# Three small changes in a decoder layer on eight cores: the last output block in two column halves, one ones-matmul per FFN norm in the second half, five accumulator banks in the last cross-attention block

### What is the reference?

```python
def rms_norm(x, g):
    xf = x.astype(jnp.float32)
    y = xf * lax.rsqrt(jnp.mean(xf * xf, axis=-1, keepdims=True) + EPS)
    return (y * g.astype(jnp.float32)).astype(x.dtype)

def swiglu_ffn(hn, w_gate_up, w_down):
    g, u = jnp.split(hn @ w_gate_up, 2, axis=-1)
    return (jax.nn.silu(g) * u) @ w_down

    h = h + parallel_mixer(rms_norm(h, ...), ...)
    h = h + memory_cross_attention(rms_norm(h, ...), ...)   # ends with @ w_co: 512 -> 1024
    h = h + swiglu_ffn(rms_norm(h, ...), w_gate_up, w_down) # 1024 -> 2 x 2816 -> 1024
```

### Which lines change?

`C_units` takes banks 0, 1, 2, 4, 5 in turn for the last block. The norms of the blocks 2 and 3 ahead of the FFN go through a new function, `rms_one`, which adds up the eight squares in f32 on VectorE and GpSimd and makes one matmul with ones where there were four. The last unit of the down projection (block 3, column group 7) becomes two units of 256 columns, in two banks, stored by SyncE's queue and by ScalarE's.

```diff
+        rsg = [view(Z + 16 * KB, 512, F32), view(162 * KB, 512, F32)]
...
+        def rms_one(src, srckey, dst, dstkey, gcol0, bank):
+
+            sq, sc = [], []
+            A, B_, C_, E_ = [rsf[0], rsg[1], rsf[1], rsg[0]]
+            on_act, on_pool = [0, 2, 4, 6, 7], [1, 3, 5]
+
+            def act_sq(n):
+                kc = on_act[n]
+                if n == 0:
+                    ACT(A, src(kc), AF.Square, [srckey(kc)], [("rsf", 0)] + old_one[0])
+                else:
+                    ACT(B_, src(kc), AF.Square, [srckey(kc)], [("rsg", 1)] + old_one[1])
+                    TT("dve", A, A, B_, ALU.add, [("rsf", 0), ("rsg", 1)], [("rsf", 0)])
+
+            def pool_sq(n):
+                kc = on_pool[n]
+                if n == 0:
+                    TT("pool", C_, src(kc), src(kc), ALU.mult, [srckey(kc)], [("rsf", 1)] + old_one[2])
+                else:
+                    TT("pool", E_, src(kc), src(kc), ALU.mult, [srckey(kc)], [("rsg", 0)] + old_one[3])
+                    TT("pool", C_, C_, E_, ALU.add, [("rsf", 1), ("rsg", 0)], [("rsf", 1)])
...
+            def m_():
+                TT("dve", rsq[0], A, C_, ALU.add, [("rsf", 0), ("rsf", 1)], [("rsq", 0)] + old_rsq)
+                MM(psb[bank], ones, rsq[0], True, True, [("rsq", 0), "ones"], [("ps", bank)])
...
+            return sq + [m_, g_] + sc
...
-                bank = ubank()
+                bank = ubank() if tb < 3 else (0, 1, 2, 4, 5)[oc % 5]
...
         def F_steps(tb, bank):
             t2 = tb % 2
+            if tb >= 2:
+                return rms_one(lambda kc: hv(kc, tb), lambda kc: ("hT", kc, tb),
...
                     bank = 4 + on % 2
+                    if half == 1 and oc == 7 and t2 == 1:
+                        for j in range(2):
+                            bk = 4 + (on + j) % 2
+                            for f in range(22):
+                                MM(psb[bk][:, 0:256], wdn[wi][:, f * 256 + ol * 128: f * 256 + ol * 128 + 128],
+                                   actv[f][:, t2 * 512 + j * 256:t2 * 512 + (j + 1) * 256], f == 0, f == 21,
+                                   [("wdn", wi), ("actT", f, t2)], [("ps", bk)])
+                            o_ = ost[(on + j) % 3][:, 0:256]
+                            c0 = j * 256
+                            TT("dve", o_, psb[bk][:, 0:256], hv(oc, tb)[:, c0:c0 + 256], ALU.add, [("ps", bk), ("hT", oc, tb)],
+                               [("ost", (on + j) % 3)])
+                            final_ops.append(DMA("sp" if j == 0 else "act", outT_v[:, oc, tb * 512 + c0:tb * 512 + c0 + 256], o_,
+                                                 [("ost", (on + j) % 3)], ()))
+                        continue
```

More of the change, by code:

```diff
@@ L930, in build_program @@
         old_rsf = [old_rsq, over([("sqb", i) for i in range(2)] + [("dst", i) for i in range(2)])]
+        old_one = [old_rsq, over([("sg", 1)]), over([("sqb", i) for i in range(2)]), over([("sg", 0)])]
         old_rsd = over(["cosT"])
@@ L972, in rms_steps, with f, h_, g_ @@
             return [f for k in range(4) for f in (sq[k], mm[k])] + [g_] + sc
+        def rms_one(src, srckey, dst, dstkey, gcol0, bank):
[16 more added lines that the diff above has]
+                    TT("pool", C_, C_, E_, ALU.add, [("rsf", 1), ("rsg", 0)], [("rsf", 1)])
+            for n in range(5):
+                def f(n=n):
+                    act_sq(n)
+                    if n < 3:
+                        pool_sq(n)
+                sq.append(f)
+            def m_():
+                TT("dve", rsq[0], A, C_, ALU.add, [("rsf", 0), ("rsf", 1)], [("rsq", 0)] + old_rsq)
+                MM(psb[bank], ones, rsq[0], True, True, [("rsq", 0), "ones"], [("ps", bank)])
+            for kc in range(8):
+                def h_(kc=kc):
+                    STT(dst(kc), src(kc), col(gcol0 + kc), rsd, ALU.mult, ALU.mult,
+                        [srckey(kc), "rsd", "cols"], [dstkey(kc)])
+                sc.append(h_)
+            def g_():
+                d = rsd
+                ACT(d, psb[bank], AF.Ln, [("ps", bank), "eps"], ["rsd"] + old_rsd, bias=col(C_EPS), scale=1.0 / D)
+                ACT(d, d, AF.Exp, ["rsd"], ["rsd"], scale=-0.5)
+            return sq + [m_, g_] + sc
         ub = {"n": 0}
@@ L1007, in F_steps @@
             t2 = tb % 2
+            if tb >= 2:
+                return rms_one(lambda kc: hv(kc, tb), lambda kc: ("hT", kc, tb),
+                               lambda kc: hnh[:, kc * 1024 + t2 * 512: kc * 1024 + t2 * 512 + 512],
+                               lambda kc: ("hnh", kc, t2), C_FFN, bank)
             return rms_steps(lambda kc: hv(kc, tb), lambda kc: ("hT", kc, tb),
@@ L1192, in do_gu @@
                     sg = sgb[n % 2]
-                    ACT(sg, psb[gb], AF.Silu, [("ps", gb)], [("sg", n % 2)] + over([("rd", 1)] + [("pt", i) for i in range(4)] + stage1_small))
+                    ACT(sg, psb[gb], AF.Silu, [("ps", gb)], [("sg", n % 2)] + over([("rsg", 0), ("rsg", 1), ("rd", 1)] + [("pt", i) for i in range(4)] + stage1_small))
                     TT("dve", actv[f][:, t2 * 512:(t2 + 1) * 512], sg, psb[ubk], ALU.mult,
```

### What does the profiler show before the change?

One profiled execution on the slowest core, in us unless ns is written; L12 is line 12 of the kernel. 1 busy time (PEld: TensorE's weight loads), 2 busy tenths in 40 slices (PEclk: granted clock), 3 DMA queues, 4 the chain that ended last, 5 costly groups with the idle time before them and its releaser, 6 DMA issues.

```text
span 976.7 us, 16597 instructions; the slowest of 8 cores (970.0 to 976.7 us)
## 1 busy us (share of the span) xinstructions
PE 942.8 (97%) x5604; PEld 467.3 (48%) x5604; DVE 443.2 (45%) x942; ACT 397.7 (41%) x753; POOL 171.9 (18%) x253
## 2 busy tenths in 40 slices
PE   3999999999998999999999999999999999999998
PEld 1555454555566764444434444444444444444443
DVE  3667846666855658666893111112431111111111
ACT  3667576666578973467861111111201111111000
POOL 1444433333420021211200000010210000010000
PEclk9999999999999999999999999999999999999999
DMA  9999642423449898000502345573592543457551
GB/s 226 143 226 301 119 79 69 98 55 80 92 98 213 232 248 189 1 1 1 87 1 42 62 71 87 87 108 85 109 176 62 86 66 65 86 84 121 116 122 54
DMA packets 67666, 103.77 MB, mean 106 GB/s; under 512 B 27904, under 2 KB 39296, under 8 KB 65408
## 3 DMA queue, kind: packets, MB, share of 16 engines
q0 software_dynamic: 28496, 50.96, 33.5%
q1 hardware_dynamic: 38944, 51.63, 17.9%
q10 hardware_dynamic: 144, 0.13, 0.0%
HBM read 141.08 MB, written 12.58 MB: 157 GB/s over the span
## 4 chain that ended last, share of the span: by engine, by line
PE 94%; DMA 2%; DVE 2%; issue 1%; ACT 1%; POOL 0%; DVEq 0%; ACTq 0%; POOLq 0%
PE psall L313 92%; PE psall L316 2%; DMA arena<-xt 2%; ACT arena L324 1%; DVE arena L331 1%; DVE arena L342 1%; DVE arena L346 0%; POOL arena L359 0%; DVE arena L336 0%; DVEq L209 0%; DVE arena L338 0%; ACTq L209 0%; DVE arena L353 0%; POOLq L256 0%
## 5 line engine op out<-in xcount | busy, mean ns | idle before, releaser
L313 PE MATMUL psall<-arena 128*128 128x512 bf16 (+5 forms) x5284 | 932.6, 336 | 29.9 <-DMA arena<-xt 16.4
L313 PEld LDWEIGHTS psall<-arena 128*128 128x128 bf16 x5284 | 447.4, 99 | 492.3 <-issue 58.6
L324 ACT ACTIVATE arena<-psall 128x512 bf16<-128x512 f32 (+4 forms) x350 | 226.6, 670 | 314.4 <-PE psall L313 290.5
L331 POOL TENSOR_TENSOR arena<-arena 128x256 f32<-128x256 bf16 (+5 forms) x192 | 125.5, 665 | 321.2 <-DVE arena L331 150.6
L324 ACT ACTIVATE arena<-arena 128x512 f32<-128x512 f32 (+6 forms) x306 | 129.0, 439 | 99.6 <-DVE arena L331 60.8
L331 DVE TENSOR_TENSOR arena<-arena,psall 128x512 bf16<-128x512 f32 x88 | 60.5, 687 | 238.9 <-PE psall L313 235.1
L331 DVE TENSOR_TENSOR arena<-psall,arena 128x512 f32<-128x512 f32 (+1 forms) x128 | 86.6, 687 | 145.8 <-PE psall L313 140.8
L342 DVE SCALAR_TENSOR_TENSOR arena<-psall,arena 128x128 bf16<-128x128 f32 (+1 forms) x358 | 107.1, 360 | 42.3 <-ACT arena L324 27.5
L331 DVE TENSOR_TENSOR arena<-arena 128x1024 bf16<-128x1024 bf16 (+3 forms) x86 | 58.8, 686 | 35.3 <-ACT arena L324 24.7
L346 DVE TENSOR_REDUCE arena<-arena 128x4 f32<-128x512 bf16 x80 | 53.9, 680 | 34.6 <-ACT arena L324 34.1
L362 POOL DMA_DIRECT2D arena<-w_gu_t x22 | 16.5, 752 | 289.9 <-PE psall L313 289.9
(11 more groups left out here) (15 smaller groups left out, 18.1 us busy)
## 6 DMA issues: line engine op xcount, KB each, us to landing
arena<-w_gu_t POOLq DMA_DIRECT2D x22, 1024.0 KB, 8.8
arena<-w_in_t SPq DMA_DIRECT2D x12, 1024.0 KB, 10.6
arena<-w_d_t POOLq DMA_DIRECT2D x8, 1408.0 KB, 17.7
arena<-xr SPq DMA_DIRECT2D x4, 2048.0 KB, 12.2
outT<-arena SPq DMA_DIRECT2D x32, 256.0 KB, 3.4
arena<-xs SPq DMA_DIRECT2D x14, 512.0 KB, 3.9
arena<-xt POOLq DMA_DIRECT2D x5, 1024.0 KB, 12.7
v_scr<-arena SPq DMA_DIRECT2D x32, 128.0 KB, 6.0
```

Of the source, the lines that this page charges most:

```text
L313: P.op("pe", lambda e: e.matmul(out, lhsT=lhsT, rhs=rhs, start=start, stop=stop), r, w, max(0.056, 0.003 + size(out) / 2400))
L324: P.op("act", lambda e: e.activation(out=out, in_=in_, func=func, **kw), r, w, 0.18 + 0.00085 * size(out))
L331: P.op(eng, lambda e: e.tensor_tensor(out=out, in0=in0, in1=in1, op=op), r, w, dcost(eng, size(out), per))
```

### How fast was the old version?

| what | value |
|---|---|
| median of 3 runs | 980.38 us |
| the runs | 980.38, 1018.49, 977.66 us |
| profiled execution, its own time | 978.07 us |
| its span, slowest core (core 1) | 976.7 us |
| spans of the 8 cores | 970.0 to 976.7 us |
| TensorE busy (matmul) | 942.8 us, 97% |
| VectorE, ScalarE, GpSimd busy | 443.2, 397.7, 171.9 us |
| share of TensorE in the chain that ended last | 94% |

### Faster or slower?

The edit hardly moved the run time (-0.34%).

The changed kernel took 975.04 us against 978.23 us for the kernel before, measured with it (medians of nine runs each). Without one run of the changed kernel and two of the kernel before, in which the cores of a die showed a lower clock, the times are 973.03 to 977.03 us and 976.99 to 980.38 us, and their ratio is 0.9966, with a 95% interval of 0.9953 to 0.998: 3.3 us less, between 2.0 and 4.6 us. By the 2% bound that is no change; beyond the uncertainty of the measurement it is faster.

A forecast was written before the change was run, and what follows sets the result against it. TensorE was taken to bound the kernel, busy for 97% of the span. Norms 1.3, banks 0.9 and end 0.6 us sum to 2.8 us off about 979, so 976.3 us was forecast, between 973.5 and 979.5.

The forecast's parts named there:

- Norms: Second FFN half's two norms: six matmuls fewer, in the first half's gapless down projection, at 0.216 us each, 1.3 us saved.
- The work moved to VectorE and GpSimd: In the second FFN half's norms, the added work of GpSimd and VectorE runs beside TensorE's path.
- Banks: Last cross block: five open accumulators instead of three let more matmuls fill TensorE's gaps; 0.9 us saved, between 0.2 and 1.5.
- the one on the wait: Last cross block: only the wait ahead of the 76 matmuls is released by this block's own eviction, so 0.2 us is sure.
- End: After the last matmul: half the columns to evict and half the bytes to store in the second half; 0.6 us saved.
- The eviction of 256 columns: After the last matmul: the second half has half the columns to evict, about 0.35 us saved from 0.69 us.
- The store: After the last eviction: the second half has half the bytes to store, perhaps 0.3 us saved.
- The way to the other side: At the very end, weight loads no longer hide behind short matmuls, 4.3 us more; cross block gaps stay; about 982 us.

### Why was the prediction right?

The forecast was 2.8 us less, in three terms; the measured difference is 3.3 us (2.0 to 4.6), and stage by stage 3.26 us. The main cause, and the largest of the three, is the last cross block: five banks instead of three took 1.44 us off it; the norms gave 1.29 us and the end 0.53 us. With only the banks put back to three, 1.45 us of the gain were gone; with the norms put back (and the store's queue, which acts behind the last matmul alone), 1.29 us.

**Norms: right.** Six ones-matmuls fewer at 0.216 us, since TensorE ran there without a gap: 1.3 us said, 1.29 us measured. (The 0.216 is 84.6 us over 391 matmuls, as the view has it, and not 84 over 391.) The work moved to VectorE and GpSimd cost nothing on the path, although it took longer there than before (below).

**Banks: the mechanism partly right, the size too small.** Said was 0.9 us, between 0.2 and 1.5; it was 1.44, just inside. The sentence that more open accumulators let more matmuls fill the gaps holds. The step that failed is the one on the wait: it was said that the last of the five waits is released by one of this block's own evictions, so that its 0.2 us were sure to go. That wait is still there after the change, 0.22 us long and ending at the same distance, 16.23 us, behind the add of squares ahead of the block. It waits for the last group of the block ahead, whose sum still holds bank 2; VectorE comes to it only after the norm's eight column scalings. VectorE works without a pause for the last 8 us up to that eviction and so fixes its time; a bank more means one column group of four matmuls, 0.86 us, done ahead of it instead of behind it. Two banks put 8 matmuls ahead, 8 x 0.216 = 1.73 us, less the 0.31 us that the first FFN matmuls then wait for bank 0. With four banks, one more than before, 0.90 us were measured.

The forecast's price came from the listed waits, five with 1.2 us in total, and that was too little to start from: the view counts a wait from the modelled end of a matmul, 0.16 us later than the next one could have started. From start to start TensorE lost 2.61 us there before, 1.73 with four banks and 1.17 with five. That the result lay in the range for this term owes something to the width of the range.

**End: right in sum.** 0.6 us said, 0.53 measured. The eviction of 256 columns took 0.42 us and not half of 0.69, so its half was worth 0.27 us and not 0.35. The store gave 0.25 us where 0.3 were said, which is luck, since two effects that the forecast did not see apart cancel in part. The smaller store landed about 0.45 us earlier, 1.88 us after its issue where it was 2.33; but the end of the program came 0.70 us after that landing, from ScalarE's queue, where it had been 0.47. The forecast put the change of queue at nothing. With both halves on SyncE's queue the program ended 0.29 us after the landing, and the time from the last eviction to the end fell from 2.68 to 2.28 us. The Trainium skill, in "SBUF — State Buffer", section "The DMA setup-cost knee", gives about 2 us and bytes / 436 GB/s for a transfer; estimated from that, 256 KB take 2.6 us and 128 KB take 2.3. The traces show 2.3 and 1.9: both are shorter here, and the step between them is 0.45 us where the estimate has 0.3.

**The way to the other side: did not happen.** If weight loads of 98 ns had not hidden behind matmuls of 0.108 us, the last stretch would have grown by up to 4.3 us; from the second half's first Silu to the last matmul it was 226.11 us before and after. Nor did TensorE stall on the new norms' sums.

### What carries over to other kernels?

Where an engine off the critical path fixes the time of a certain event, count what the busy engine can have done by then: an empty accumulator bank is worth a column group of work in advance. Count lost time from the start of one matmul to the start of the next: so counted the gaps added up to the gain here, while the listed idle times (1.2 us before, 0.2 after) did not. Give the empty banks to the work that is ready, and see which buffer the next stage will wait for, since part of the gain came back there. A change of a third of a per cent is read from stretches between events that both kernels have, core by core; spans and single times of the slowest core scatter by more than that.

### What did the runs show of the hardware?

An f32 add of two SBUF tiles on VectorE takes 0.69 us alone. Of the eight such adds in the new norms, four began with 0.3 us or more of a GpSimd instruction still to run, and these took 0.85 to 1.52 us. GpSimd in its turn needs 1.04 us alone for the square of a tile and 1.27 us for an add of two; beside VectorE's adds they took up to 1.30 and 1.61 us. Timeline, changed kernel, core 0:

```profile
660.54 5.03 POOL L331 TENSOR_TENSOR arena<-arena 128x512 f32<-128x512 f32 x4 [21.02 <-DVE arena L331]
664.61 1.51 DVE L331 TENSOR_TENSOR arena<-arena 128x512 f32<-128x512 f32 x1 [0.83 <-ACT arena L324]
...
671.68 6.91 POOL L331 TENSOR_TENSOR arena<-arena 128x512 f32<-128x512 f32 x5 [6.11 <-DVE arena L331]
...
678.28 0.86 DVE L331 TENSOR_TENSOR arena<-arena 128x512 f32<-128x512 f32 x1 [0.23 <-ACT arena L324]
```

and groups of instructions in the kernel before, core 1, 668 to 746 us:

```profile
L331 POOL TENSOR_TENSOR arena<-arena 128x512 f32<-128x512 f32 x5 | 5.2, 1036 | 15.6 <-DVE arena L331 15.6
L331 DVE TENSOR_TENSOR arena<-arena 128x512 bf16<-128x512 f32 x6 | 4.1, 685 | 1.9 <-PE psall L313 1.9
```

In the kernel before the two engines took turns; in the new norm they run side by side and get in each other's way; TensorE did not notice. The Trainium skill, in "SBUF — State Buffer", section "SBUF: two separate sides", says that a VectorE operation with two SBUF inputs and a GpSimd operation that reads SBUF exclude each other for a whole instruction. The trace agrees: GpSimd's instructions end at 660.54 + 5.03 = 665.57 and 671.68 + 6.91 = 678.59 us, VectorE's adds at 666.12 and 679.14, both 0.55 us later, although the two had overlapped for 0.96 us in the one case and 0.31 in the other. All four adds show the same 0.55 us on all eight cores.

The down projection's weights have little to spare. The two loads of 1408 KB that are issued inside the first half's down projection landed 12 to 17 us after their issue in the kernel before, and in some of the experiments as late as 20.7 us; TensorE then waited for them, as on core 3 of the kernel with four banks (timeline):

```profile
721.89 24.29 PE L313 MATMUL psall<-arena 128*128 128x512 bf16 x104 [1.99 <-DMA arena<-w_d_t]
```

That core lost more than the 2 us. Right behind the wait its granted clock stood at half, the 1.2 GHz level, for 3.4 us, with matmuls 0.43 us apart in place of 0.216, which cost another 1.7 us.

In the changed kernel one core lost 0.33 us in that stretch, in the kernel before none. With fewer ones-matmuls in the down projection, 90 matmuls instead of 93 or 94 lie between the moment that frees a weight buffer and the first use of its next load, so a load has 0.6 to 0.9 us less to land in. Part of what the norms give can be lost where loads land late; how often was not measured. The shorter norms are not the only reason: with the norms put back one core of eight still lost 0.7 us.
